# Decoder block: x loaded in quarters ahead of the row vectors, and its transposes moved into the first matmul group

**Trace summary.** The page is one execution under the profiler, slowest core; times in us unless marked ns, Lnnn a source line. Parts: engine busy times, 40 slices in busy tenths (PEclk is TensorE's granted clock), DMA queues, the critical chain, the costliest instruction groups (busy, mean ns, idle before and its releaser), DMA issues.

```text
span 1524.7 us, 18763 instructions
## 1 busy us (share of the span) xinstructions
PE 1515.2 (99%) x7124; PEld 1260.2 (83%) x7124; DVE 1046.0 (69%) x1238; ACT 788.6 (52%) x885; POOL 73.4 (5%) x121
## 2 busy tenths in 40 slices
PE   9999999999999999999999999999999999999999
PEld 7888888888888888888888888888888888888887
DVE  6866645777776877876555555578887555578976
ACT  6555445666654544544444545555554545555543
POOL 5000000000040100100000000000000000000000
PEclk9999999999999999999999999999999999999999
DMA  8555554444444434445655555556666555556662
GB/s 287 177 210 183 185 184 163 143 163 152 164 154 165 139 138 160 141 141 184 235 187 179 192 184 190 190 192 197 203 199 205 188 180 187 189 192 200 216 209 95
DMA packets 140291, 276.08 MB, mean 181 GB/s; under 512 B 7104, under 2 KB 7616, under 8 KB 139968
## 3 DMA queue, kind: packets, MB, share of 16 engines
q1 hardware_dynamic: 138960, 273.05, 53.6%
q10 hardware_dynamic: 1264, 2.13, 0.4%
HBM read 273.06 MB, written 2.10 MB: 180 GB/s over the span
## 4 chain that ended last, share of the span: by engine, by line
PE 94%; DVE 3%; issue 1%; ACT 1%; DMA 0%; SPq 0%; DVEq 0%; ACTq 0%
PE acc L491 66%; PE wk L910 7%; PE acc L910 7%; PE wk L886 5%; PE wk L507 3%; PE acc L886 2%; DVE lo L1368 1%; PE wk L754 1%; PE wk L629 1%; PE wk L602 1%; DVE diag L1387 1%; PE wk L745 1%; PE wk L589 0%; DMA x_tok<-in_x 0%; DVE both__109 L1387 0%
## 5 line engine op out<-in xcount | busy, mean ns | idle before, releaser
L1368 DVE TENSOR_TENSOR lo<-raw,hi 128x1024 fp32r<-128x1024 f32 x384 | 469.7, 1228 | 348.7 <-ACT hi L939 339.8
L939 ACT ACTIVATE hi<-raw 128x1024 fp32r<-128x1024 f32 x383 | 405.0, 1058 | 430.2 <-PE acc L491 421.4
L491 PE MATMUL acc<-hi,st_hi 128*128 128x512 f32 x1312 | 524.8, 400 | 1.9 <-DVE gates L1684 1.6
L491 PE MATMUL acc<-lo,st_hi 128*128 128x512 f32 x1312 | 512.0, 390 | 0.0
L491 PE MATMUL acc<-hi,st_lo 128*128 128x512 f32 x1312 | 511.3, 390 | 0.0
L491 PEld LDWEIGHTS acc<-lo,st_hi 128*128 128x128 f32 x1312 | 246.3, 188 | 52.2
L491 PEld LDWEIGHTS acc<-hi,st_hi 128*128 128x128 f32 x1312 | 246.8, 188 | 51.1 <-issue 2.6
L491 PEld LDWEIGHTS acc<-hi,st_lo 128*128 128x128 f32 x1312 | 246.9, 188 | 48.0 <-issue 1.0
L1316 ACT ACTIVATE hi<-raw 128x1024 fp32r<-128x1024 f32 x116 | 122.9, 1062 | 136.0 <-PE wk L910 116.4
L1933 DVE TENSOR_TENSOR lo<-raw,hi 128x1024 fp32r<-128x1024 f32 x116 | 141.2, 1222 | 52.0 <-ACT hi L1316 49.4
L910 PE MATMUL wk<-hi,u_hi 128*128 128x512 f32 x160 | 62.3, 389 | 0.0
(11 more groups left out here) (296 smaller groups left out, 1701.9 us busy)
## 6 DMA issues: line engine op xcount, KB each, us to landing
raw<-in_w_ff SPq DMA_DIRECT2D x128, 1024.0 KB, 5.2
raw<-in_w_in SPq DMA_DIRECT2D x99, 1024.0 KB, 4.8
raw<-in_w_out SPq DMA_DIRECT2D x16, 1024.0 KB, 5.2
raw<-in_w_gdn_proj SPq DMA_DIRECT2D x8, 1024.0 KB, 5.1
raw<-in_w_swa_proj SPq DMA_DIRECT2D x4, 1024.0 KB, 5.1
x_tok<-in_x SPq DMA_DIRECT2D x2, 1024.0 KB, 9.7
x<-in_x SPq DMA_DIRECT2D x1, 2048.0 KB, 7.8
raw<-in_w_in SPq DMA_DIRECT2D x2, 512.0 KB, 8.1
```

The lines of the kernel that those rows point to most:

```text
L491: last = pe.matmul(acc[:, t], w[:, k0 + 2 * m + kk, P * t:P * t + P], v[:, (i + more) % PIECES, kk, :], start=m == 0 and kk == 0 and a == ...
L939: act.activation(hi[:, (i + more) % PIECES], raw[:, i // 2 % RAW, 2 * (i % 2):2 * (i % 2) + 2, :], ACT.Copy)\
L1368: dve.tensor_tensor(lo[:, (i + more) % PIECES], raw[:, i // 2 % RAW, 2 * (i % 2):2 * (i % 2) + 2, :], hi[:, (i + more) % PIECES].bitcast(F ...
```

**Old kernel.**

| what | value |
|---|---|
| time, median of 3 (lowest to highest) | 1525.93 us (1525.46 to 1526.3) |
| span of the profiled execution | 1524.7 us |
| TensorE matmul busy | 1515.2 us (99%) |
| VectorE / ScalarE / GpSimd busy | 1046.0 / 788.6 / 73.4 us |
| HBM read | 273.06 MB, 180 GB/s over the span |
| first accumulating matmul of group 0 starts | 14.27 us |
| TensorE busy from 0 to 10, 10 to 20, 20 to 30, 30 to 40 us | 7.04, 9.72, 10.00, 10.00 us |
| ScalarE busy in the same stretches | 1.28, 7.10, 8.17, 8.96 us |
| TensorE's waits in the first 80 us | 1.5 us for x, 1.2 us for the constants, 0.3 us for a low part, 0.2 us for the convolution rows |

**Task.**

```python
D_MODEL, SEQ = 2048, 256
def _rmsnorm(x, w):
    y = x32 * lax.rsqrt(jnp.mean(jnp.square(x32), axis=-1, keepdims=True) + EPS)
    return (y * w.astype(jnp.float32)).astype(x.dtype)
...
h = _rmsnorm(x, ln1_w[l])
proj = jnp.einsum("bsd,de->bse", h, w_in[l])
...
q = _rope(_rmsnorm(q.reshape(b, s, SWA_HEADS, HEAD_DIM), q_norm_w), positions)
k = _rope(_rmsnorm(k.reshape(b, s, SWA_HEADS, HEAD_DIM), k_norm_w), positions)
...
x = x + jnp.einsum("bsd,de->bse", mixed, w_out[l])
h = _rmsnorm(x, ln2_w[l])
u = jax.nn.relu(jnp.einsum("bsd,df->bsf", h, w_ff1[l]))
x = x + jnp.einsum("bsf,fd->bsd", jnp.square(u), w_ff2[l])
```

**Modification.** The loads of x become four quarters, the first of them ahead of everything else on SyncE's queue, with weight tiles between them. The row vectors move to ScalarE's queue, and the positions and inverse frequencies to SyncE's behind the first weights. Only one quarter of x and the first norm's row are turned ahead of group 0; three quarters are turned inside it, and the second norm's row, the convolution rows and the masks' products inside the group after it. On ScalarE and VectorE the steps of the first groups are reordered, and the early matmuls on constants are changed in number and width. The names of new semaphores are left out below.

```diff
@@ -68,8 +68,8 @@
 BASE = 1152
 RAW = 4
 PIECES = 4
-FIRST_SPLITS = {1: 0, 3: 1, 5: 2, 7: 3}
-WARM = (3, 5)
+FIRST_SPLITS = {1: (0,), 3: (1, 2), 7: (3,)}
+WARM = (1, 3, 5)
 LEVELS = 6
 IN_BLOCKS = 4
 
...
@@ -320,16 +320,18 @@
                 else:
                     sp.wait_ge(lo_ready, a + 2 * which + 2)
 
-            sp.dma_start(rows[0:KC, 0, :], ln1_w.rearrange("(k p) -> k p", p=P)).then_inc(ev["w_rows"], 16)
-            sp.dma_start(rows[KC:2 * KC, 0, :], ln2_w.rearrange("(k p) -> k p", p=P)).then_inc(ev["w_rows"], 16)
-            sp.dma_start(rows[0:96, 1, :], conv_w.rearrange("j (b p) -> (j b) p", p=P)).then_inc(ev["w_rows"], 16)
-            sp.dma_start(x_tok[:, :, 0:D // 2], x_v[:, :, 0:D // 2]).then_inc(ev["x_left"], 16)
+            def x_quarter(n):
+                sp.dma_start(x_tok[:, :, N * n:N * n + N], x_v[:, :, N * n:N * n + N]).then_inc(ev[f"x_in{n}"], 16)
+
+            x_quarter(0)
             sp.dma_start(raw[:, 0, 0:2], w_in_v[:, 0:2, span(COL_SWA, N)]).then_inc(ev["w_first"], 16)
             sp.dma_start(raw[:, 0, 2:4], w_in_v[:, 2:4, span(COL_SWA, N)]).then_inc(landed[0], 16)
-            tile(0, 1, w_in_v, 4, COL_SWA, first=True)
-            sp.dma_start(x_tok[:, :, D // 2:D], x_v[:, :, D // 2:D]).then_inc(ev["x_right"], 16)
-            tile(0, 2, w_in_v, 8, COL_SWA, first=True)
-            tile(0, 3, w_in_v, 12, COL_SWA, first=True)
+            for j in range(1, 4):
+                x_quarter(j)
+                tile(0, j, w_in_v, 4 * j, COL_SWA, first=True)
+            with nc.allow_non_contiguous_dma(reason="256 positions"):
+                sp.dma_start(pos_i[:], positions.rearrange("(t p) -> p t", p=P)).then_inc(ev["pos_ready"], 16)
+            sp.dma_start(invf[:], inv_freq.partition_broadcast(P)).then_inc(ev["pos_ready"], 16)
             sp.dma_start(bc[:, 0, :], q_norm_w.partition_broadcast(P)).then_inc(ev["w_bcast"], 16)
             sp.dma_start(bc[:, 1, :], k_norm_w.partition_broadcast(P)).then_inc(ev["w_bcast"], 16)
             sp.dma_start(gnw[:], gdn_norm_w.partition_broadcast(P)).then_inc(ev["w_head"], 16)
@@ -392,6 +394,7 @@
                 select(v, [[0, P // dil], [1, dil]], 0, -1, ALU.not_equal, 1.0, (ev["res_made"], 1 + g), ev["res_made"])
 
 
+            pool.wait_ge(ev["x_split_lo"], KC)
             pool.wait_ge(ev["res_mask"], 1)
             v = swa_mask[:, :, 1, :]
             select(v, [[0, NG], [-1, P]], 0, 1, ALU.is_ge, NEG, (ev["res_mask"], 1), ev["swa_mask_made"])
@@ -516,33 +519,32 @@
             pe.wait_ge(ev["ones_made"], 1)
             warm(WARM[0], 4)
             pe.wait_ge(ev["ident_made"], 2)
-            pe.wait_ge(ev["w_rows"], 48)
-            pe.transpose(wk[:, 4, 0:2 * KC], rows[0:2 * KC, 0, :], ident[0:2 * KC, 0:2 * KC])
-            pe.transpose(wk[:, 4, P:P + 96], rows[0:96, 1, :], ident[0:96, 0:96]).then_inc(ev["rows_turned"], 1)
-            pe.wait_ge(ev["res_made"], 1 + NG)
-            for g, dil in enumerate(DILS):
-                last = pe.matmul(wk[:, 5, P * g:P * g + P], res_ind[0:dil, g, :], res_ind[0:dil, g, :],
-                                 start=True, stop=True)
-            last.then_inc(ev["res_product"], 1)
+            pe.wait_ge(ev["w_ln"], 16)
+            pe.transpose(wk[:, 4, 0:KC], rows[0:KC, 0, :], ident[0:KC, 0:KC]).then_inc(ev["rows_turned"], 1)
+            warm(WARM[1], 1)
 
             def first_turn(n):
                 at = (0, 2, 4, 0)[n]
-                dst = wk[:, at:at + 2, :].rearrange("p a (b t) -> p (a b) t", t=TT * P)
-                turn(lambda t, b: x_tok[:, t, N * n + P * b:N * n + P * b + P], dst, ev["x_turned"])
-
-            pe.wait_ge(ev["x_left"], 16)
+                pe.wait_ge(ev[f"x_in{n}"], 16)
+                for b in range(4):
+                    for t in range(TT):
+                        dst = wk[:, at + b // 2, TT * P * (b % 2) + P * t:TT * P * (b % 2) + P * t + P]
+                        last = pe.transpose(dst, x_tok[:, t, N * n + P * b:N * n + P * b + P], ident[:])
+                    if b == 3 or (n == 0 and b == 1):
+                        last.then_inc(ev["x_turned"], 1)
+
             first_turn(0)
-            first_turn(1)
-            warm(WARM[1], 2)
+            warm(WARM[2], 2)
             pe.sem_inc(piece_used, PIECES)
             pe.sem_inc(acc_free, TT)
             pe.wait_ge(ev["x_split_lo"], 2)
 
+            def second_turn():
+                pe.wait_ge(ev["x_split_lo"], 4)
+                first_turn(1)
+
             def third_turn():
-                pe.wait_ge(ev["x_split_lo"], 8)
-                pe.wait_ge(ev["x_right"], 16)
-                pe.wait_ge(ev["cols_made"], 2)
-                pe.wait_ge(ev["res_mask"], 1)
+                pe.wait_ge(ev["cols_made"], 1)
                 first_turn(2)
 
             def fourth_turn():
@@ -550,6 +552,17 @@
 
             def x_chunks(n):
                 return lambda: pe.wait_ge(ev["x_split_lo"], n)
+
+            def rows_turn():
+                pe.wait_ge(ev["x_split_lo"], 12)
+                pe.wait_ge(ev["w_rows"], 32)
+                pe.transpose(wk[:, 4, 0:KC], rows[32:32 + KC, 0, :], ident[32:32 + KC, 32:32 + KC])
+                pe.transpose(wk[:, 4, P:P + 96], rows[0:96, 1, :], ident[0:96, 0:96]).then_inc(ev["rows_turned"], 1)
+                pe.wait_ge(ev["res_made"], 1 + NG)
+                for g, dil in enumerate(DILS):
+                    last = pe.matmul(wk[:, 5, P * g:P * g + P], res_ind[0:dil, g, :], res_ind[0:dil, g, :],
+                                     start=True, stop=True)
+                last.then_inc(ev["res_product"], 1)
 
             def a_turn(n):
                 def step():
@@ -561,10 +574,13 @@
 
             for g in range(9):
                 if g == 0:
-                    group(g, g, 8, st_hi, st_lo, mid={0: x_chunks(4)},
-                          after={1: third_turn, 2: fourth_turn, 3: x_chunks(12), 5: x_chunks(16)})
+                    group(g, g, 8, st_hi, st_lo, mid={0: second_turn, 2: third_turn, 4: fourth_turn},
+                          after={1: x_chunks(8), 3: x_chunks(12), 5: x_chunks(16)})
                 else:
-                    group(g, g, 8, st_hi, st_lo, after={3: a_turn(g - 1)} if g <= 6 else {})
+                    after = {3: a_turn(g - 1)} if g <= 6 else {}
+                    if g == 1:
+                        after[1] = rows_turn
+                    group(g, g, 8, st_hi, st_lo, after=after)
 
 
             def b_turn(n):
@@ -978,12 +994,12 @@
 
 
             act.preload_act_table_set("trig_and_small")
-            with nc.allow_non_contiguous_dma(reason="256 positions"):
-                act.dma_start(pos_i[:], positions.rearrange("(t p) -> p t", p=P)).then_inc(ev["pos_ready"], 16)
-            act.dma_start(invf[:], inv_freq.partition_broadcast(P)).then_inc(ev["pos_ready"], 16)
+            act.dma_start(rows[0:KC, 0, :], ln1_w.rearrange("(k p) -> k p", p=P)).then_inc(ev["w_ln"], 16)
+            act.dma_start(rows[32:32 + KC, 0, :], ln2_w.rearrange("(k p) -> k p", p=P)).then_inc(ev["w_rows"], 16)
+            act.dma_start(rows[0:96, 1, :], conv_w.rearrange("j (b p) -> (j b) p", p=P)).then_inc(ev["w_rows"], 16)
 
             def first_hi(k):
-                act.wait_ge(ev["x_turned"], k // 4 + 1)
+                act.wait_ge(ev["x_turned"], 1 + (k + 2) // 4 if k < 4 else k // 4 + 2)
                 src = wk[:, (0, 2, 4, 0)[k // 4] + k % 4 // 2, TT * P * (k % 2):TT * P * (k % 2) + TT * P]
                 act.activation(st_hi[:, k], src, ACT.Copy, scale=lncol[:, k:k + 1]).then_inc(ev["x_split_hi"], 1)
 
@@ -995,7 +1011,8 @@
                     act.wait_ge(ev["w_first"], 16)
                     act.activation(hi[:, 0], raw[:, 0, 0:2, :], ACT.Copy).then_inc(hi_ready, 1)
                 elif k in FIRST_SPLITS:
-                    split(0, FIRST_SPLITS[k])
+                    for i in FIRST_SPLITS[k]:
+                        split(0, i)
 
             def right_hi(n):
                 def step():
@@ -1009,11 +1026,14 @@
 
             def x_sum(t):
                 def step():
+                    for n in range(4):
+                        act.wait_ge(ev[f"x_in{n}"], 16)
                     f(x_scr[:], x_tok[:, t], ACT.Square, (ev["x_square"], t) if t else None, ev["x_square"],
                       accum_out=ssx[:, t:t + 1])
                 return step
 
             def x_factor():
+                x_sum(1)()
                 f(lnx, ssx, ACT.Ln, (ev["x_square"], 2), ev["x_square"], scale=1.0 / D, bias=EPS)
                 f(rstd1, lnx, ACT.Exp, (ev["x_square"], 3), ev["x_square"], scale=-0.5)
                 act.wait_ge(ev["x_square"], 4)
@@ -1038,7 +1058,7 @@
 
             for n in range(6):
                 if n == 0:
-                    steps = {1: right_hi(2), 2: right_hi(3), 3: x_sum(0), 4: x_sum(1), 5: sines, 6: x_factor}
+                    steps = {2: right_hi(2), 3: x_sum(0), 4: right_hi(3), 5: sines, 6: x_factor}
                 else:
```

(29 more changed lines are left out.)

**After the run.** The edit hardly moved the run time (+0.31%).

The kernel after takes 1530.40 us (median of 6 runs, 1530.18 to 1531.37) against 1526.02 us for the kernel before (6 runs, 1525.28 to 1526.30). The ratio is 1.0031, with a 95% interval of 1.0021 to 1.0041: slower by 4.4 us. The profiled execution of after has a span of 1528.7 us, 4.0 us more than the span of before; those 4.0 us are looked for here.

What follows compares the result with a forecast made beforehand. TensorE was taken to bound the kernel; a group 1 start 0.6 us earlier, less row turns and a wait at the rotated block, summed to about +0.3 us: 1526.2 us, between 1523.5 and 1528.2.

Steps and rivals of the forecast that it cites:

- The earlier start: Start of TensorE's stream: x's first quarter lands near 4.9 us, first accumulating matmul near 9.5 instead of 14.27 us, 4.8 us earlier.
- The gain given back at the read-out: Before group 1: 10.8 us chain to ScalarE's bank 0 read-out, TensorE work left 6.8 us; group 1 only 0.6 us earlier.
- the price of the idle stretch: TensorE ahead of group 1: 6.8 us of work left against a 10.8 us chain; no clock drop counted behind the wait.
- The forecast sum of +0.3 us: Whole kernel: small gain at group 1's start lost to row turns and a wait at the rotated block, about +0.3 us.
- The row turns: Inside group 1 on TensorE: some 0.8 us of added work for turning rows.
- The tables and the rotated block: Rotary tables one step later push the rotated block's end from 49.08 to about 50 us; TensorE waits there again.
- The other side: First quarter lands earlier, ScalarE's chain shorter: group 1 at about 35 us, 1523 us; chance of over 0.2% faster 0.13.
- the start of the chain: Eleventh block of six matmuls of group 0: 17.6 us after the stream's start near 9.5 us.
- One reading of the forecast: TensorE in the kernel before: idle for only about 3 us, all in the first 17 us.

**Why the prediction was wrong.**

The forecast was 1526.2 us, between 1523.5 and 1528.2; the kernel takes 1530.4 us, 4.4 us more than before. The main cause is the new order of the small steps in the first matmul group: VectorE's reduction of the rotary angles now stands one step later, and ScalarE's second sum of squares two steps later, behind the sines. So ScalarE reads out the first PSUM bank only at 38.51 us, TensorE stands idle for 4.2 us ahead of the second group (group 1), and its clock falls to half behind that. With these steps alone put back into the changed kernel it took 1524.95 us, 5.45 us less; with the new order of steps alone in the kernel before, that took 1532.07 us, 6.0 us more. The loads by quarters are not the cause: with them, and the steps put back, the kernel is at 0.9991 of the time before (0.9982 to 1.0000).

- **The earlier start.** Forecast: the first accumulating matmul near 9.5 instead of 14.27 us. Measured: 10.30 us. The first quarter of x was turned from 5.46 us on, not from 4.9. The low half of the first piece was ready at 9.72 us; what the first matmul still stood behind were the matmuls on constants, ten records of 256 columns in 3.43 us against 2.32 us before. The mechanism was right, the size off by 0.8 us.
- **The gain given back at the read-out.** Forecast: from the eleventh block of six matmuls of group 0, which frees the buffer of group 1's first piece, to group 1's first matmul it is 10.8 us of work on three engines, while TensorE has 6.8 us left, so group 1 starts near 37.9 us. Measured: 10.87 us from the first high half of group 1 (28.47 us) to the first matmul (39.34 us), and a wait of 4.2 us. This was the right step. Group 1 came 1.4 us later than forecast because that chain started at 28.47 instead of 27.1 us: 0.8 us from the start of the stream, and about 0.5 us because the eleventh block ended 18.1 us behind that start (at 28.38 us) and not 17.6. The late tile of group 1 (28.45 us) added less than 0.1 us.
- **What failed: the price of the idle stretch.** The forecast sum of +0.3 us took a wait of 4 us as 4 us and went on at full pace behind it. But the granted clock fell from 1.00 to 0.50 (2.4 to 1.2 GHz) less than a microsecond after TensorE took up work again, and the first 24 matmuls took 7.31 us. When the idle stretch was filled with matmuls on constants, which moved nothing else forward, those 24 took 5.71 us and the kernel 1528.95 us, 1.45 us less. The trace of before had a hint: TensorE waits 1.5 us for x there, and from 9 to 12 us the granted clock is 0.50 to 0.52. The Trainium skill, "TensorE: Matmul & The Clock Gate", Part 1, says that "the default state is throttled, and activity releases the throttle"; this trace agrees, with 0.50 after 4.2 us of idle time.
- **The row turns.** Forecast: 0.8 us for turning the second norm's row, the convolution rows and the masks' products inside group 1. Measured: 1.25 us, and the 24 matmuls behind them took 5.59 instead of 5.45 us. Together 1.4 us, 0.6 more than counted; this share stays when the steps are put back.
- **The tables and the rotated block.** Forecast: the block done about 50 us, and another wait of TensorE there. Measured: done at 51.01 us, but TensorE reached the turn only at 53.42 us, and shows no wait; group 1 was late by then for the reasons above.
- **The other side.** The strongest way named was towards faster, group 1 at about 35 us and 1523 us in all. With the steps put back it does start at 35.32 us, 3.2 us earlier than before, but the time is 1524.95 us, 1.1 us less than before, with an interval that reaches 1.0000: the row turns and the breaks in the stream took 1.6 us of the earlier start.

So three terms were short: the low clock by 1.6 us, which the sum put at nothing; the start of the chain by 1.4 us; the row turns and the breaks in the stream around them by about 0.8 us (0.6, and 0.2 behind the wait). Together they are about the 3.7 us by which the sum missed the spans (+4.0 against +0.3). The clock was the largest of them, but it does not explain the miss alone: with the idle stretch filled the kernel still took 1528.95 us, above the range. How the 5.45 us of the steps divide was shown for one of them: with the angle reduction alone put back the kernel took 1526.69 us, 3.71 us less; the second sum of squares and the tables were put back only together with it.

One reading of the forecast was wrong without bearing on its sum: TensorE was idle for 9.5 us before (1524.7 - 1515.2), of which 3.2 us lie in the first 20 us, and not for about 3 us in all.

**What to carry to other kernels.**

When the busiest engine gets its first work earlier, follow the small engines up to the next buffer that it needs from them: the gain lasts only as far as the latest of those steps. Count that chain by adding the instructions between two hand-overs, as was done here to within 0.1 us, and place work that nobody waits for yet (a sum of squares) into the gap in which an engine would wait (for the angles). And price an idle stretch of TensorE at more than its length when the clock may fall behind it: here 4.2 us of waiting cost another 1.6 us, and a wait of 2.2 us in the same place did not.

**What the runs showed of the hardware that was not expected.**

- Ahead of group 1, behind more than 20 us of unbroken matmuls, waits of 4.2 us were followed by a granted clock of 0.50 (in two kernels), and waits of 2.2, 0.9 and 0.5 us left it at 1.00. So moving the read-out 2.07 us forward brought 3.71 us. At the start of the kernel before, 0.50 also followed a wait of only 1.5 us behind eight short matmuls on rows, so the length of the wait is not all.
- In the kernel after, the clock didn't fall during the idle stretch as the records show it: the first three matmuls behind it ran at 1.00, one every 0.23 to 0.31 us, and then the pace went to one every 0.43 us. In the kernel before, at its start, it fell within the wait (0.84 from 7.6 to 9.0 us, then 0.50).
- In the first microseconds the granted clock reads 1.00 while the pace says otherwise: ten records of matmuls on constants took 3.43 us in the kernel after (7.22 to 10.65 us, clock 1.00 in the windows there) and 2.32 us in the kernel before (12.25 to 14.57 us, clock 1.00). What held the first ones back was not tried.
- Each break in the stream costs something at the full clock too: from the first start to the start of what follows, 24 matmuls behind a wait or behind the row turns took 5.59 to 5.66 us in these kernels, against 5.44 us unbroken.
